# Attention phase of a hybrid decoder: values moved into the next step, gate and probabilities turned together, engines reordered

**Trace summary.** The page is one execution under the profiler, slowest core; times in us unless marked ns, Lnnn a source line. Parts: engine busy times, 40 slices in busy tenths (PEclk is TensorE's granted clock), DMA queues, the critical chain, the costliest instruction groups (busy, mean ns, idle before and its releaser), DMA issues. The chain is left out here.

```text
span 2547.2 us, 55195 instructions
## 1 busy us (share of the span) xinstructions
PE 2496.2 (98%) x20706; PEld 2047.9 (80%) x20706; DVE 1704.5 (67%) x3230; ACT 1112.1 (44%) x2542; POOL 1168.7 (46%) x1119
## 2 busy tenths in 40 slices
PE   8999989999999999999999999899999999999998
PEld 6788868888888788878878888688888887887887
DVE  5777777777776676654557777777777776766343
ACT  4455465555555510133334454555555554102322
POOL 2234315555556611487412343165555556115863
PEclk9999999999999999999999999999999999999999
DMA  5455552011110488765734555610111104887532
GB/s 182 162 172 185 179 189 66 27 43 43 47 34 25 175 284 296 273 200 188 250 121 166 187 172 172 206 35 31 43 43 43 39 33 178 317 275 262 172 135 91
DMA packets 176099, 365.44 MB, mean 143 GB/s; under 512 B 19104, under 2 KB 98464, under 8 KB 170272
## 3 DMA queue, kind: packets, MB, share of 16 engines
q1 hardware_dynamic: 175504, 363.11, 41.5%
q10 hardware_dynamic: 432, 0.08, 0.0%
HBM read 227.14 MB, written 137.89 MB: 143 GB/s over the span
## 5 line engine op out<-in xcount | busy, mean ns | idle before, releaser
L1942 PE MATMUL r_Z<-w_rec_parts,w_rec_xh 128*128 128x512 f32 x1920 | 610.6, 399 | 1.8 <-DVE r_kT L1763 0.9
L1942 PEld LDWEIGHTS r_Z<-w_rec_parts,w_rec_xh 128*128 128x128 f32 x1920 | 348.1, 188 | 72.0 <-issue 3.6
L1942 PE MATMUL r_Z<-w_rec_parts,w_rec_xl 128*128 128x512 f32 x960 | 376.1, 392 | 0.0
L124 PE MATMUL a_Z<-w_attn_high,w_attn_xh 128*128 128x512 f32 (+1 forms) x816 | 302.8, 371 | 12.0 <-DVE w_attn_low L211 9.7
L124 PE MATMUL a_Z<-w_attn_low,w_attn_xh 128*128 128x512 f32 (+1 forms) x816 | 291.0, 357 | 0.0
L124 PE MATMUL a_Z<-w_attn_high,w_attn_xl 128*128 128x512 f32 (+1 forms) x816 | 290.9, 356 | 0.0
L1644 ACT ACTIVATE r_E<-r_E 128x512 f32<-128x512 f32 x230 | 145.4, 632 | 295.9 <-DVE r_E L1800 293.5
L1535 POOL TENSOR_TENSOR r_qE<-r_qT,r_E 128x256 f32<-128x256 f32 x230 | 183.8, 799 | 193.7 <-ACT r_E L1644 127.5
L1942 PEld LDWEIGHTS r_Z<-w_rec_parts,w_rec_xl 128*128 128x128 f32 x960 | 180.2, 188 | 39.3
L1535 POOL TENSOR_TENSOR r_kE<-r_kT,r_E 128x256 f32<-128x256 f32 x230 | 200.0, 870 | 0.0
L124 PEld LDWEIGHTS a_Z<-w_attn_high,w_attn_xh 128*128 128x128 f32 x816 | 155.1, 190 | 40.4 <-issue 20.2
(11 more groups left out here) (340 smaller groups left out, 6413.0 us busy)
## 6 DMA issues: line engine op xcount, KB each, us to landing
dram_h_rows<-o_hb SPq DMA_DIRECT2D x34, 512.0 KB, 3.8
o_raw<-dram_hT SPq DMA_DIRECT2D x34, 512.0 KB, 4.3
o_hb<-dram_h_rows SPq DMA_DIRECT2D x34, 512.0 KB, 3.9
dram_y_all<-o_hb SPq DMA_DIRECT2D x34, 512.0 KB, 4.0
w_attn_xraw<-dram_xT SPq DMA_DIRECT2D x33, 512.0 KB, 5.1
w_rec_slot<-dram_w_in SPq DMA_DIRECT2D x16, 1024.0 KB, 8.5
o_mraw<-dram_mixT SPq DMA_DIRECT2D x32, 512.0 KB, 5.6
dram_hT<-o_hT SPq DMA_DIRECT2D x128, 128.0 KB, 2.6
```

Source lines behind the costliest of these rows:

```text
L124: mm = pe.matmul(out, a[:, c, :], b[:, c, :], start=(first and c == chunks[0] and a is xh and b is wh), stop=(last and c == chunks[-1] and ...
L1942: mm = pe.matmul(banks[what], x[:, c, :], w[:, cols[what]], start=(c == 0 and x is xh[k] and w is wh[c]), stop=(c == KC - 1 and x is xl[k]))
```

**Starting point.**

| what | value |
|---|---|
| median of 3 runs | 2552.95 us (2548.57 to 2555.37) |
| profiled execution | 2549.0 us, span 2547.2 us |
| busy | PE 98%, PEld 80%, DVE 67%, ACT 44%, POOL 46% |
| granted TensorE clock | 0.997 of full |
| one attention step, from query/key transposes to the next ones | 300.89 to 320.19 us |
| PE idle in 100 to 420 us for u (L1204), once | 0.5 us |
| PE idle in 100 to 420 us for the unfolded probabilities (L1239), once | 0.3 us |
| PE busy in 200 to 250 us | 49.88 us |

**Reference program.**

```python
q, k, v, g_attn, ... = jnp.split(x @ w_in, ...)
q = _rope(q, pos); k = _rope(k, pos)
s = einsum('bnqhgd,bnkhd->bnhgqk', q, k) * HEAD_DIM ** -0.5     # own and previous block of 128 keys
s = where((diff >= 0) & (diff < WINDOW), s, NEG_INF)
m = maximum(max(s), sink)
pexp = exp(s - m)
attn = einsum('bnhgqk,bnkhd->bnqhgd', pexp / (sum(pexp) + exp(sink - m)), v)
attn = _rmsnorm(attn, attn_g) * silu(g_attn)                    # then concatenated with the recurrence, times w_out
```

**Modification.** On TensorE a step has now two stays outside the projections: after `z_kv` the query/key transposes of tile n, the values of tile n-1 and the scores of tile n; after the first half of `z_g` the sum of squares of tile n-1, the gate of tile n-2 and the probabilities of tile n. `attnT` gets a second buffer. The values are written in T and in a free quarter of Z's second bank, the gate transposes in the third bank of SC (the last two tiles use other places). The other engines, the stores and the loads follow the new order.

```diff
             def step(j, k):                                   # TensorE
+                z_kv(j + k, 1 - k)
                 transpose_qk(j, k)
-                z_kv(j + k, 1 - k)
-                sum_squares(j - 1 + k, 1 - k)
+                values(j - 1 + k, 1 - k)
                 score(j, k)
                 z_q(j + k, 1 - k)
-                transpose_gate(j - 1 + k, 1 - k)
                 z_g(j + k, 1 - k, 0)
+                sum_squares(j - 1 + k, 1 - k)
+                pe.wait_ge(*S["exp_done"].at(KV * (2 * j + k) + KV))
+                transpose_gate(j - 1, k)
                 transpose_probs(j, k)
                 z_g(j + k, 1 - k, 1)
-                values(j, k)
...
             z_g(1, 0, 1)                                      # TensorE, ahead of the first step
-            pe.wait_ge(*S["scaled"].at(1))
-            pe.wait_ge(*S["normed"].at(1))
-            for c in range(4):
-                t = pe.transpose(T[:, c * P:(c + 1) * P], u[:, c * P:(c + 1) * P], C["ident"][:, :])
-            t.then_inc(S["gT_ps"].sem, 1)
-            values(0, 1)
...
             step(PAIRS - 1, 1)                                # TensorE, behind the last step
+            transpose_gate(PAIRS - 1, 0)
+            values(PAIRS - 1, 1)
...
+        valued_low = T[:, :].rearrange("p (h t) -> p h t", h=4)[:, :, 0:64]
+        valued_high = Z[:, 768:1024].rearrange("p (h t) -> p h t", h=4)
+        valued_last = SC[:, 1536:2048].rearrange("p (h t) -> p h t", h=4)[:, :, 64:P]
+        def gate_bank(n):
+            return T[:, :] if isinstance(n, int) and n >= NT - 2 else SC[:, 1024:1536]
...
-            def rest(j, k, c=None):                           # ScalarE
+            def step(j, k, i=None):
+
+                copy_qkT(j, k)
+                copy_attnT(j - 1 + k, 1 - k)
+                move_v(j, k)
+                if i is not None:
+                    high_part(i, 2 * (1 - k))
                 exps(j, k)
+                split_high(j + 1, k)
+                if i is None:
+                    first_gate()
                 copy_v(j + k, 1 - k)
                 gate_tanh(j + k, 1 - k)
-                if c is not None:
-                    high_part(*c)
-                copy_attnT(j, k)
-                move_v(j + k, 1 - k)
+                if i is not None:
+                    high_part(i, 1 + 2 * (1 - k))
...
             def step(j, k, *chunks):                          # VectorE
-                sum_squares(j - 1 + k, 1 - k)
                 row_max(j, k)
-                scale_gate(j - 1 + k, 1 - k)
+                sum_rows(j - 1 + k, 1 - k)
+                divide(j, k)
                 for c in chunks[0:1]:
                     low_part(c, 2 * (1 - k))
-                divide(j, k)
                 rope(j + k, 1 - k)
-                gated(j - 1 + k, 1 - k)
+                mean_square(j - 1 + k, 1 - k)
+                if not (isinstance(j, int) and (j, k) == (1, 0)):
+                    gated(j - 1, k)
                 unfold(j, k)
+                scale_gate(j - 1 + k, 1 - k)
                 gates(j + k, 1 - k)
...
-                root(j - 1, 1)                                # GpSimd
                 split_low(j + 1, 0)
                 rope_sum(j, 1)
+                root(j - 1, 1)
...
                 exchange_part(c)                              # the DMA queue
+                load_x(j + 2, 0)
                 store_mix(j - 1, 1)
-                load_x(j + 2, 0)
                 exchange_part(c + 1)
-                store_mix(j, 0)
                 exchange_part(c + 2)
                 if j + 2 < PAIRS:
                     load_x(j + 2, 1)
+                store_mix(j, 0)
                 exchange_part(c + 3)
```

More of the change, by code:

```diff
@@ L499, in attention_phase @@
         nsink = sb("nsink", [P, 12])
-        attnT, squared, per_row = sb("attnT", [P, 4, P]), sb("squared", [P, 4, P]), sb("per_row", [P, P])
+        attnT0, squared, per_row = sb("attnT0", [P, 4, P]), sb("squared", [P, 4, P]), sb("per_row", [P, P])
         u = sb("u", [P, AW])
@@ L514, in attention_phase @@
         fourth = sb("part3", [P, D])
-        sb("room_for_last_tiles", [P, 2680 - D])
+        attnT = [attnT0, sb("attnT1", [P, 4, P])]
+        sb("room_for_last_tiles", [P, 2680 - D - AW])
         ahead, never = sb("ahead", [P, P]), sb("never", [P, P])
@@ L525, in attention_phase @@
         turned = SC[:, 0:1024].rearrange("p (h c) -> p h c", h=HEADS)
-        valued = [t.rearrange("p (h t) -> p h t", h=4) for t in (T[:, :], SC[:, 1536:2048])]
+        valued_low = T[:, :].rearrange("p (h t) -> p h t", h=4)[:, :, 0:64]
+        valued_high = Z[:, 768:1024].rearrange("p (h t) -> p h t", h=4)
+        valued_last = SC[:, 1536:2048].rearrange("p (h t) -> p h t", h=4)[:, :, 64:P]
         q_dec = qT[:, 0:2, :].rearrange("p a (b h t) -> p (a b) h t", h=4, t=DEC_SEQ)
@@ L531, in attention_phase, with valued @@
         own, before = slice(P, 2 * P), slice(0, P)
+        def valued(n, half):
+            if half == 0:
+                return valued_low
+            return valued_last if isinstance(n, int) and n >= NT - 2 else valued_high
+        def gate_bank(n):
+            return T[:, :] if isinstance(n, int) and n >= NT - 2 else SC[:, 1024:1536]
         part = [weights.beside[n][:, :] for n in ("part0", "part1")] + [kcT[:, :, :].rearrange("p b d -> p (b d)"), fourth[:, :]]
@@ L635, in _ @@
             load_x(2, 0)
-            sp.wait_ge(*S["uT_out"].at(1))
-            for c in range(4):
-                sp.dma_start(dram["mixT"][NT - 1, :, c, :], mixT[0][:, c, :]).then_inc(S["mix_st0"].sem, 16)
             sp.dma_start(C["gains"][:, 0:KC, 0], dram["gains"][layer]).then_inc(S["gains_in"].sem, 16)
@@ L646, in _ @@
             load_x(2, 1)
+            sp.wait_ge(*S["uT_out"].at(1))
+            for c in range(4):
+                sp.dma_start(dram["mixT"][NT - 1, :, c, :], mixT[0][:, c, :]).then_inc(S["mix_st0"].sem, 16)
             for j in range(1, PAIRS - 1):
@@ L738, in _ @@
                 c = 4 * (j - 1)
-                root(j - 1, 1)
                 split_low(j + 1, 0)
                 rope_sum(j, 1)
+                root(j - 1, 1)
                 combine(c)
                 combine(c + 1)
-                root(j, 0)
                 split_low(j + 1, 1)
                 rope_sum(j + 1, 0)
+                root(j, 0)
                 combine(c + 2)
             j = PAIRS - 1
-            root(j - 1, 1)
             split_low(j + 1, 0)
             rope_sum(j, 1)
-            root(j, 0)
+            root(j - 1, 1)
             lead.split_low(pool, 0)
             rope_sum(j + 1, 0)
+            root(j, 0)
             root(j, 1)
@@ L821, in copy_attnT @@
                 act.wait_ge(*S["pv_done"].at(n + 1))
-                wait(act, S["uT_out"], n)
-                for r in (0, 64):
-                    copy = act.activation(attnT[:, :, r:r + 64], valued[r // 64][:, :, r:r + 64], ACT.Copy)
+                if not isinstance(n, int) or n > 2:
+                    act.wait_ge(*S["uT_out"].at(n - 1))
+                for half in range(2):
+                    copy = act.activation(attnT[k][:, :, 64 * half:64 * half + 64], valued(n, half), ACT.Copy)
                 copy.then_inc(S["attnT_done"].sem, 1)
                 wait(act, S["ms_done"], n)
-                for r in (0, 64):
-                    square = act.activation(squared[:, :, r:r + 64], valued[r // 64][:, :, r:r + 64], ACT.Square)
+                for half in range(2):
+                    square = act.activation(squared[:, :, 64 * half:64 * half + 64], valued(n, half), ACT.Square)
                 square.then_inc(S["squared"].sem, 1)
@@ L849, in high_part, with first_gate @@
                 act.activation(part_high[:, :], part[k], ACT.Copy, scale=C["gains"][:, c, :]).then_inc(S["w_high"].sem, 1)
-            def rest(j, k, c=None):
+            def step(j, k, i=None):
[4 more added lines that the diff above has]
+                    high_part(i, 2 * (1 - k))
                 exps(j, k)
+                split_high(j + 1, k)
+                if i is None:
+                    first_gate()
                 copy_v(j + k, 1 - k)
                 gate_tanh(j + k, 1 - k)
-                if c is not None:
-                    high_part(*c)
-                copy_attnT(j, k)
-                move_v(j + k, 1 - k)
+                if i is not None:
+                    high_part(i, 1 + 2 * (1 - k))
+            def first_gate():
+                act.wait_ge(*S["gT_ps"].at(1))
+                act.activation(mixT[0][:, :, :], gate_bank(0), ACT.Copy).then_inc(S["uT_out"].sem, 1)
             act.wait_ge(*S["kcT_ps"].at(1))
@@ L884, in _ @@
             copy_v(1, 0)
-            act.wait_ge(*S["gT_ps"].at(1))
-            act.activation(mixT[0][:, :, :], T[:, :], ACT.Copy).then_inc(S["uT_out"].sem, 1)
             gate_tanh(1, 0)
[L888 to L894, removed]
-            with act.Fori(2, PAIRS) as j:
[L896 to L903, removed]
+            step(1, 0)
```

(41 more changed lines are left out.)

**Predicted.** TensorE was taken to bound the attention loop. 5.6 us from grouping and 1.6 us of waits ahead of the loop gave 7 us off, less about 1 us for new waits: 2547 us, range 2536 to 2558 us.

**After the run.** New time over old: 1.0121, so slower.

| kernel | median | ratio to the kernel before (95% interval) |
|---|---|---|
| before (run beside it) | 2550.76 us | 1 |
| changed | 2581.88 us (2577.69 to 2584.9) | 1.0121 (1.0108 to 1.0135) |

The account below looks back on a forecast made before the run.

Parts of the forecast that it names:

- Grouping the short work in two stays saves 0.2 us a step: TensorE's attention steps: two returns and one or two entries go, 0.15 to 0.25 us a step, 5.6 us over 28 steps.
- Ahead of the steps 1.6 us of waits go: Ahead of the attention loop: waits for u and unfolded probabilities get more room, about 0.8 us a layer.
- The copy of the turned queries and keys keeps 0.3 to 0.5 us of slack: ScalarE's copy out of PSUM, 0.76 us, now hidden only by the values, 1.61 us; 0.3 to 0.5 us left.
- The other chains keep about 2 us: Attention step: exponentials and division end some 2 us before probabilities are turned; unfolding ends before the next step's values.
- The strongest way to the other side: Attention steps: late copies, or ScalarE's high parts held by later stores, 0.6 us a step, 17 us in all; 2563 us.
- Slower by over 0.3%: Whole kernel: the outcome of a slowdown beyond 0.3%, given a chance of 0.17.
- New waits cost about 1 us: Whole kernel: allowance of about 1 us for new waits, taken off the 7 us gained.
- TensorE's new order by itself makes the loss: Attention steps: TensorE asks for the key/value bank 2 us earlier and pays whatever other engines do; no chance given.

**Why the prediction was wrong.**

The main cause of the measured loss: with the change, the first high/low weight part of each step stands in the way twice. On ScalarE its high part stands ahead of the exponentials and waits for the store of the part before (they start up to 3.5 us later than the maxima allow); on VectorE its low part stands between division and rotation, and GpSimd's split of the next tokens, which now starts right behind the exponentials, draws it out from 1.28 to 3.43 us. Rotation and the copy of the values come so late that TensorE, whose new order begins with the key/value projection, waits for the copy 20 times, 28.8 us in all (1.6 us before). With TensorE's new order both together are needed: with the exponentials ahead of the high part, but VectorE and GpSimd still meeting (2.59 us), the kernel took 2542.6 us; with the rounding of the next tokens, and so GpSimd's split, ahead of the exponentials and the high part left in its place it took 2537.8 us. Neither has a wait for the copy in its steps, so taking either away is enough.

Point by point:

- *Grouping the short work in two stays saves 0.2 us a step.* The saving is there and the term was too small. Where the waits are gone, a step takes 18.96 us instead of 19.30 us, 0.34 us less; over 28 steps 9.5 us. Layer 1's attention is 6.6 us shorter in the same pair of traces. The best variant, with the first high part moved behind the exponentials, takes 2533.3 us, a ratio of 0.9931.
- *Ahead of the steps 1.6 us of waits go, in each layer 0.5 us for u and 0.3 us for the unfolded probabilities.* The waits for the unfolded probabilities fell from 3.6 to 0.5 us over the launch, while those for u did not shrink (0.9 us before, 0.9 us in the best variant, 2.0 us in the changed kernel).
- *The copy of the turned queries and keys keeps 0.3 to 0.5 us of slack.* This held. TensorE waits for it nowhere in the attention steps; the copy ends 0.26 us ahead of the first score matmul in the changed kernel (209.17 and 209.43 us) and 0.46 us ahead in the best variant.
- *The other chains keep about 2 us.* This is the step that failed. I counted the exponentials, the division and the unfolding, and did not follow the chain division, low part, rotation, copy of the values, key/value projection, although the diff put the low part into it and took the transposes and the values (2.1 us of TensorE's time) out from ahead of the projection. Nor did I ask what runs beside the low part: in the trace of the kernel before it takes 1.28 us at 310.29 us, where GpSimd is idle. Undisturbed, this chain does keep about 2 us: in the best variant the copy ends at 213.43 us and the next key/value projection starts about 2.5 us later. With 2.15 us more for the low part and exponentials up to 3.5 us late it is more than used up.
- *The strongest way to the other side: the high parts wait for later stores, 0.6 us a step, 2563 us.* The mechanism was one half of the cause; as a size, the step that was read became 2.5 us longer instead of 0.6 us, and the loss was 31 us instead of 10 us. Slower by over 0.3% was given a chance of 0.17.
- *New waits cost about 1 us.* The waits for the copied values grew by 27.2 us, and the clock dips that came with them cost about 9 us more. Less the 9.5 us saved that is 27 us; the two attention phases are 15.6 and 13.5 us longer in the traces, 29 us. The other 5 us of the span's 34.1 us lie outside them, where VectorE operations of 11 us, held while GpSimd worked, made TensorE wait 8.3 us in the two output phases (0 us before).

That TensorE's new order by itself makes the loss was a rival. It fell: with that order kept, four different single moves, one on VectorE and three on ScalarE, brought 30 to 49 us back. The old order with only two moves of the change (VectorE's low part behind the division, ScalarE's rounding behind the exponentials) took 2625.9 us: the low part took 3.45 us there too, and TensorE waited 53.6 us in the steps for the unfolded probabilities. In that order the meeting made a loss without late exponentials, which started as soon as the maxima were there.

How the meeting on the low part and the store wait share the loss in TensorE's new order can be read step by step in the changed kernel. The low part takes 3.4 us in every step. TensorE does not wait for the copy where the exponentials start 0.9 us late; it waits 0.4 to 0.6 us where they are 1.4 to 1.5 us late, and 1.8 to 2.1 us where they are 2.7 us late or more. So behind the meeting the exponentials may still come about 0.9 us late, and most of what the store wait adds beyond that TensorE waits for. They are links of one loop (late low part, late store, late high part, late exponentials, late low part). Why the store wait differs so much from step to step stays open.

**What to carry to other kernels.**

When a change moves pieces between engines' programs, write down for each piece of the critical engine what it now waits for, and follow each chain with what newly stands in it; here the slack of the projection that was moved to the front of the step shrank from about 5 us to 2.5 us even without a meeting. Look up what every other engine does at the new time of a moved operation, as its duration in the old trace holds only for its old neighbours. Side work that waits for a store belongs behind the work that others wait for: here, one line moved turned a loss of 1.2% into a gain of 0.7%.

**What the runs showed of the hardware.**

- VectorE and GpSimd held each other up for whole operations. Three different VectorE operations, each with two tensor inputs in SBUF, were held until GpSimd's 2.3 to 2.6 us operation ended: the low part (3.43 instead of 1.28 us), the sum of 128x4 numbers (2.34 instead of 0.15 us, its end within 0.02 us of GpSimd's) and the small maximum (2.29 instead of 0.16 us). The other way round, GpSimd's split took 2.77 instead of 2.39 us where the low part had started 0.76 us ahead of it. In the kernel before, GpSimd's split ran beside VectorE's work on PSUM (305.50 to 307.89 us, beside a predicated copy at 306.29 us), which kept its 0.69 us. The Trainium skill, page "SBUF — State Buffer", section "Who interferes with whom", says that a VectorE instruction with two SBUF inputs contends with a GpSimd instruction that reads SBUF, that the port pair they share is an exclusive lock, and that issue order decides who blocks. These traces agree, with one thing beside it: a VectorE operation was held for 10.99 us while at least seven of GpSimd's operations ran one after the other, so the hold did not end with the operation that was under way.
- Waits of 2 us a step came with dips of TensorE's clock. In the changed kernel 227.5 to 231.5 us were run at 0.57 of the clock after such waits; the mean over the launch fell from 0.997 to 0.993, and to 0.989 in the kernel that waited longest. Here 28.8 us of waits came with about 9 us lost to the clock. With 19 waits of up to 1.1 us and 16.1 us in all, the mean stayed at 0.998.
